# Fourteen taps of a depthwise convolution moved from the projection stage into the compression units, and two raw chunks rounded ahead of two exponentials

## The edit

Behind the projection tiles z = 0 to 8, seven taps each were done (2 and then 5). Now 2 are done, and then 5, 5, 5, 3, 3, 4, 3, 0 and 3; behind tile 7 the rotation stands ahead of its two taps instead of between the taps. That leaves 34 taps instead of 20 for the compression units: three more in unit 0, two more in unit 1, and the others at the calls that found nothing left before, in unit 2, in unit 3 and behind it. For the last unit, chunk 2 is rounded by ScalarE ahead of the two exponentials of the sample attention and chunk 3 ahead of the exponential of the compressed probabilities, where both stood behind all three. VectorE makes the low parts of chunks 0 and 1 ahead of the window maximum, and those of chunks 2 and 3 ahead of the two normalisations. The arithmetic is the same.

```diff
+TAPS_BEHIND = (5, 5, 5, 3, 3, 4, 3, 0, 3)
...
             x_evac(7, 0)
             x_evac(7, 1)
+            x_evac(7, 2)
             act.wait_ge(s_dV, DV_SMAX)
             act.activation(Ss[:, 0:PAST + 1], Ss[:, 0:PAST + 1], ACT.Exp, bias=dsm[:, 8:9], accum_out=dsm[:, 9:10])\
                 .then_inc(s_dA, 1)
             act.wait_ge(s_dV, DV_WMAX)
             act.activation(Sw[:, 0:WIN + 1], Sw[:, 0:WIN + 1], ACT.Exp, bias=dsm[:, 4:5], accum_out=dsm[:, 5:6])\
                 .then_inc(s_dA, 1)
+            x_evac(7, 3)
             act.wait_ge(s_cV, 3)
             act.activation(Pc, Pc, ACT.Exp).then_inc(s_cX, 1)
-            x_evac(7, 2)
-            x_evac(7, 3)
             gelu(6)
...
                     if z < 9:
                         if n % 2 == 1:
                             block_lo((n + 7) // 2)
+                        if z == 7:
+                            rope(1)
                         conv(CT - 1, 2)
                         if z == 3:
                             rope(0)
-                        if z == 7:
-                            rope(1)
-                        conv(CT - 1, 5)
+                        conv(CT - 1, TAPS_BEHIND[z])
...
                 if u == 0:
+                    conv_some(3)
                     compressed_scores()
                     new_keys()
...
-                conv_some(2)
+                conv_some(3 if u == 1 else 2)
                 x_lo(u + 1, 3)
                 if u == 2:
                     sample_conv()
                 if u < 3:
-                    conv_some(2)
+                    conv_some(3 if u == 1 else 2)
             conv_some(TAPS * CT)
...
             assert nv[0] == DV_SMAX
+            x_lo(7, 0)
+            cmp_out_evac(5)
+            x_lo(7, 1)
             dve.wait_ge(s_scx, N_SCX)
             v(dve.tensor_reduce(dsm[:, 4:5], Sw[:, 0:WIN + 1], AX.X, ALU.max, negate=True))
             assert nv[0] == DV_WMAX
-            x_lo(7, 0)
-            cmp_out_evac(5)
-            x_lo(7, 1)
...
             for bi, S_, n_, o, na in ((0, Ss, PAST, 8, DA_SS), (1, Sw, WIN, 4, DA_WE)):
+                x_lo(7, 2 + bi)
                 dve.wait_ge(s_dA, na)
...
-            x_lo(7, 2)
-            x_lo(7, 3)
             dve.wait_ge(s_ta, CT + 1)
             tvi(dve.reciprocal(rb[:, :], rb[:, :]))
```

## The computation

```python
def dwconv(u_ext, w, b):
    y = lax.conv_general_dilated(u_ext, w[:, None, :].astype(u_ext.dtype), window_strides=(1,), padding='VALID',
                                 dimension_numbers=('NWC', 'WIO', 'NWC'), feature_group_count=CONV_CH)
    return y + b

def conv_tail(y, ln_g, ln_b):
    return jax.nn.silu(layer_norm(y, ln_g, ln_b))

def compress(rows, w1, b1, w2, pe):
    ...
    first = jnp.einsum('bnjgd,jdh->bngh', ch, w1[:CMP_STRIDE])
    second = jnp.einsum('bnjgd,jdh->bngh', ch, w1[CMP_STRIDE:])
    bias = b1 + jnp.einsum('jd,jdh->h', pe, w1)
    h = jax.nn.gelu(first[:, :-1] + second[:, 1:] + bias)
    return jnp.einsum('bngh,hd->bngd', h, w2)
```

## Where the time went without the edit

| what | us |
|---|---|
| median of 3 runs | 755.7 (755.67 to 757.75) |
| the profiled execution's own time | 759.16 |
| span of the profiled execution | 757.4 |
| TensorE busy | 731.1 (97%) |
| VectorE busy | 458.1 (60%) |
| ScalarE busy | 251.0 (33%) |
| GpSimd busy | 319.7 (42%) |

### Its profile

One profiled execution on the slowest core, in us unless ns is written; L12 is line 12 of the kernel. 1 busy time (PEld: TensorE's weight loads), 2 busy tenths in 40 slices (PEclk: granted clock), 3 DMA queues, 4 the chain that ended last, 5 costly groups with the idle time before them and its releaser, 6 DMA issues.

```text
span 757.4 us, 14843 instructions
## 1 busy us (share of the span) xinstructions
PE 731.1 (97%) x6184; PEld 690.0 (91%) x6184; DVE 458.1 (60%) x673; ACT 251.0 (33%) x460; POOL 319.7 (42%) x131
## 2 busy tenths in 40 slices
PE   8999999899999998999999999999999999999993
PEld 6999999888898765799999999999999999999992
DVE  5999998687558788722685334700036777633136
ACT  6421335344656777642433222100002222210021
POOL 1200003022210022013444668668667786686674
PEclk9999999999999999999999999999999999999997
DMA  9543345467624921103323121442322313223103
GB/s 342 192 113 112 92 161 145 122 184 236 242 73 146 275 8 57 56 2 112 112 88 136 57 97 70 167 146 76 111 78 90 111 56 111 95 72 111 55 2 113
DMA packets 36036, 87.51 MB, mean 116 GB/s; under 512 B 7329, under 2 KB 23249, under 8 KB 29393
## 3 DMA queue, kind: packets, MB, share of 16 engines
q1 hardware_dynamic: 28752, 64.12, 27.0%
q0 software_dynamic: 3456, 16.78, 6.5%
q10 hardware_dynamic: 3776, 5.89, 2.1%
HBM read 80.38 MB, written 8.47 MB: 117 GB/s over the span
## 4 chain that ended last, share of the span: by engine, by line
PE 74%; DVE 12%; issue 8%; ACT 3%; DMA 2%; ACTq 1%; SPq 0%; DVEq 0%
PE PA L1633 23%; PE PB L1633 23%; PE PB L1985 6%; DVE yC L1099 3%; PE PB L1644 2%; PE PA L1644 2%; PE PR L1800 2%; PE PR L2070 2%; PE PS L1822 2%; DVE smx L1439 1%; DMA wraw<-wblk_dram 1%; DVE wL L1051 1%; PE PS L2044 1%; PE PS L2107 1%; PE PB L2022 1%
## 5 line engine op out<-in xcount | busy, mean ns | idle before, releaser
L503 POOL TENSOR_TENSOR wH<-wraw,zero 128x2048 fp32r<-128x2048 f32 x29 | 105.3, 3632 | 110.5 <-PE PB L1633 87.0
L506 POOL TENSOR_TENSOR wL<-wraw,wH 128x2048 fp32r<-128x2048 f32 x29 | 139.6, 4812 | 2.3
L1535 DVE TENSOR_TENSOR hL<-h,hH 128x520 f32 (+1 forms) x32 | 64.6, 2022 | 47.1 <-ACT hH L981 47.1
L979 ACT ACTIVATE h<-rl 128x520 f32<-128x520 f32 x32 | 20.4, 638 | 209.3 <-DVE rl L1530 208.6
L1099 DVE SCALAR_TENSOR_TENSOR yC<-uP,vec,yC 128x512 f32<-128x512 f32 (+1 forms) x135 | 83.7, 683 | 0.1
L1633 PE MATMUL PA<-hL,wH 128*128 128x260 f32 x240 | 67.7, 282 | 0.0
L1633 PE MATMUL PB<-hL,wH 128*128 128x260 f32 x240 | 67.7, 282 | 0.0
L1633 PE MATMUL PA<-hH,wL 128*128 128x260 f32 x240 | 67.7, 282 | 0.0
L1633 PE MATMUL PA<-hH,wH 128*128 128x260 f32 x240 | 67.7, 282 | 0.0
L1633 PE MATMUL PB<-hH,wL 128*128 128x260 f32 x240 | 67.7, 282 | 0.0
L1633 PE MATMUL PB<-hH,wH 128*128 128x260 f32 x240 | 67.7, 282 | 0.0
(11 more groups left out here) (514 smaller groups left out, 2247.7 us busy)
## 6 DMA issues: line engine op xcount, KB each, us to landing
wraw<-wblk_dram SPq DMA_DIRECT2D x41, 1024.0 KB, 4.8
wraw<-wblk_dram SPq DMA_DIRECT2D x10, 512.0 KB, 4.9
xT<-x_fm_dram SPq DMA_DIRECT2D x4, 520.0 KB, 5.3
xT<-x_fm_dram SPq DMA_DIRECT2D x1, 2080.0 KB, 12.7
y_fm_dram<-xT SPq DMA_DIRECT2D x8, 260.0 KB
rkw<-cwk_dram SPq DMA_DIRECT2D x8, 256.0 KB, 2.8
s_win_dram<-cwk_dram ACTq DMA_DIRECT2D x1, 2044.0 KB
s_win_dram<-cwv_dram ACTq DMA_DIRECT2D x1, 2044.0 KB
```

What stands on the lines that cost most here:

```text
L503: pool.tensor_tensor(wH[1 - s][:, :], wraw[s][:, :], zero[:, :].broadcast_to([P, BW]), ALU.add)\
L506: pool.tensor_tensor(wL[1 - s][:, :], wraw[s][:, :], wH[1 - s][:, :].bitcast(F32), ALU.subtract)\
L979: act.activation(h2[c % 2][:, :], rl[c % 2][:, :], ACT.Square).then_inc(s_h2, 1)
L1535: dve.tensor_tensor(lo, h2[c % 2][:, :], hi.bitcast(F32), ALU.subtract).then_inc(s_hl, 1)
```

## Forecast, written ahead of the run

TensorE was taken to bound the kernel, busy for 731.1 of 757.4 us, so only its idle time could be won. Sum: 755.7 - 3.6 - 1.3 + 0.3 = 751.1 us, range 749.0 to 753.6 us in 8 cases of 10.

## On the chip

The kernel needs nearly the same time, 0.23% less.

The change made the kernel slightly faster, by less than half of what was forecast: the ratio of the time to that of before is 0.9977, with a 95% interval of 0.9967 to 0.9988. In microseconds, the medians of 20 runs each are 754.13 (752.99 to 755.97) and 755.79 (754.14 to 759.88), a gain of 1.7 us where 4.6 were forecast. The profiled executions differ by more, 753.9 against 757.4 us of span. The one of before (759.16 us of its own time) lies 3.4 us above the median of its kernel, the one of after (755.72 us) 1.6 us above its own, so half of the 3.5 us between the two traces belongs to the executions and not to the change. Times of several executions are medians; a ratio with its interval comes from the runs of both kernels together and need not equal the ratio of the two medians.

A forecast was written before the change was run, and what follows sets the result against it.

The forecast's parts named there:

- The gaps at the end of the projection stage go, worth 3.6 us: Projection stage's end: VectorE, relieved of fourteen taps, catches up, closing TensorE's two 1.9 us gaps; 3.6 us won.
- Taps added to units 1 to 3 cost 0.3 us in late low parts: Units 1 to 3: added taps go into VectorE's short waits while TensorE is busy; 0.3 us charged for late low parts.
- the danger at the low parts: Units 1 to 3: taps delaying x_lo by 0.7 us in eight places lose some 5.6 us, ending near 756.7 us.
- The last unit brings 1.3 of its 1.6 us: Last unit: low parts ahead of the normalisations close TensorE's 1.6 us gap, but only about 1.3 us come through.
- the long reciprocal keeps its place behind the same work: Last unit, VectorE: the reciprocal stays behind the same work, so only about 1.3 of 1.6 us come through.
- the packed stretch: Last unit: VectorE is packed from the long reciprocal until the last compressed-value copy near 241 us, which TensorE needs.
- The attention shifts as a whole: Behind the units: the attention and the feed-forward behind it shift as a whole; no separate gain or loss in the sum.

## Looking back

### Why the prediction was right in its direction and wrong in its size

The change won 1.7 us (ratio 0.9977, interval 0.9967 to 0.9988) where 4.6 us were forecast. **The main cause of the outcome:** with fourteen taps fewer, VectorE is no longer late at the end of the projection stage, and TensorE's waits there (2.2 to 3.8 us in three traces of kernels with the old taps) are gone; but 1.3 us of it is lost again in unit 3, where TensorE waits for a key copy that stands behind two of the moved taps, and the new order of the last unit brings nothing that can be told from zero. With those two taps done behind the copy instead, the ratio went from 0.9977 to 0.9955, the median from 754.13 to 752.93 us, and the wait vanished. With the taps moved and the last unit in its old order the kernel had the whole gain (ratio 0.9978). The moved taps come with one more step, the rotation ahead of the two taps behind tile 7; no run separates the two.

Point by point:

- *The gaps at the end of the projection stage go, worth 3.6 us.* Right in mechanism, and rather too large for a typical execution. In the trace after, TensorE has no wait between 106 and 148 us. The kernel that has no stall in unit 3 either, and so nothing lost behind this term, came out 2.5 us below the kernel before by the medians (752.93 against 755.46 us) and 3.4 us by the ratio (0.9955, interval 2.0 to 4.7 us). The size of 3.6 us was read from one execution that took 3.4 us more than its kernel's median. Part of the gap hangs on a DMA. The last token store, 4 KB, landed 5.56 us after its issue in that trace, 5.26 in a second trace of the kernel before and about 4.3 in the trace of the kernel with only the last unit's new order, and both ScalarE and VectorE stood still for it. It is issued while key gathers and windows begin, with the DMA engines at 75% from 124 to 130 us. The Trainium skill ("DMA: Bandwidth & Descriptors", section "Queues, rings and completion order") says that a semaphore's increment lands only after every earlier write of that DMA engine, across its queues. That would fit a small store held up by large loads, but no run here isolates it, and the DMA share does not order the three cases: it was 81% where the store landed after 4.3 us. The change issues this store at 120.70 instead of 126.95 us (6.3 us sooner; the forecast said some 4), ahead of those gathers and windows, and VectorE goes on at 124.79 us without waiting for it.
- *Taps added to units 1 to 3 cost 0.3 us in late low parts.* This step failed: they cost 1.3 us, in one place, and not at a low part. The forecast judged the stage by its average (TensorE busy throughout, VectorE with short waits) and put the danger at the low parts. At the end of unit 2 VectorE already did 2.8 us of sample convolution in one piece before the key copy, and behind it there was almost nothing to spare: VectorE took the copy up without having waited for it, ended it at 185.45 us, and TensorE came for it at 185.68 us. Two taps ahead of it (1.54 us) made TensorE wait 1.25 us. The three taps added to unit 0 and the two to unit 1 cost nothing that shows.
- *The last unit brings 1.3 of its 1.6 us.* This step failed too: it brings nothing that can be told from zero (alone: 756.21 us, ratio 1.0015, interval 0.9994 to 1.0036). The forecast said that the long reciprocal keeps its place behind the same work. It does not: chunk 2's rounding now stands ahead of the exponentials and waits 1.27 us for its transpose, so against the last transpose of raw chunks the first exponential starts 1.9 us later (0.7 us behind it instead of 1.2 us ahead), and the reciprocal 1.15 us later. From there VectorE is packed up to the copy that the second stretch of value products needs, and that copy had just this much to spare: before, it ended at 240.99 us and TensorE came at 242.14 us. TensorE reaches those products 17.38 us after that transpose, before and with the new order alone. The forecast had seen the packed stretch but not that its start moved.
- *The attention shifts as a whole.* The traces agree once the clock is taken into account. In the first pair of traces the change seems to give back 1 us behind the units (511.6 us from the transposes of the probabilities to the end before, 512.6 after), and the granted clock there was 0.90 and 0.67 in two windows of 4 us before and 0.73, 0.50 and 0.91 in three after. The second trace of the kernel before had 0.50 and 0.64 there and took 512.5 us, as the change did. The kernel before had another low window in unit 0 (0.57 from 138 to 142 us), which its second trace does not have.

The terms as they turned out in the traces: 2.9 to 3.8 us won in the projection stage (from the start of the token transposes at 104 us to the compressed scores in unit 0, two traces with the old taps and a full clock there took 36.5 and 37.4 us, that of the change 33.6), 1.3 us lost in unit 3, nothing from the last unit. The sum is 1.6 to 2.5 us, and 1.7 was measured. The 2.9 and 3.8 us are more than the waits in those two traces add up to (2.2 and 3.0 us). A bracket counts from the modelled end of the last product, 0.28 us behind its start, while in an unbroken row of these products the next one starts after 0.12 us; so each wait costs some 0.15 to 0.2 us more than its bracket says, and another 0.2 us went behind the last of them, where the same eight transposes took 1.25 instead of 1.04 us.

### What to carry to other kernels

Work moved into an engine's idle time is to be fitted in at each place, not on average: for every place, look at the next result of that engine that another one needs, at how long the engine had waited before making it, and at how long the result then lies ready before its reader comes. The two together are the room. For the key copy they were 0 and 0.23 us, 1.54 us of taps were put ahead of it, and 1.3 us came out as a wait. An engine that took up its next result without waiting may still have room if the reader comes late. Closing a gap on the busiest engine wins only what the slowest chain beside it lets through, so measure the start of that chain against the busy engine again after reordering. And take the size of a gap from more than one execution when it hangs on when a transfer lands.

### What the runs showed of the hardware

The granted clock of TensorE fell for single stretches in executions of one and the same kernel at different places: to 0.57 over 4 us from 138 us on in one trace of the kernel before, after 1.92 us of idle time, and not at all there in another, after 1.66 us. Between 244 and 256 us, behind an idle 0.7 us and among small products, all six traces show a stretch below full speed. TensorE's two levels are 1.2 and 2.4 GHz, and windows of 1 us inside these stretches show 0.50, the lower level: two whole windows in the first trace of the kernel before, and six in its second trace (one of them 0.51) and in that of the change.

The time of an execution follows its mean granted clock, in every kernel here. With the change, two executions at 0.995 took 753.0 and 753.3 us, and six at 0.989 took 755.2 to 756.0 us. Of 29 executions of the kernel before, six at 0.995 took 754.1 to 755.4 us and eight at 0.989 took 756.5 to 757.0 us; its two longest, 760.0 and 761.2 us, had 0.986 and 0.987. So two single traces can differ by over 2 us for this alone, more than the change brought. Compared at equal clock, by the medians, the change brought 1.1 us at 0.989 and 1.5 us at 0.995.
